# Moving the HGRN2 decay work and one PSUM read of the RG-LRU input between slots of an eight-core decoder layer

### What does this kernel compute?

```python
h = rms_norm(x, ln_gains[l, 0])
proj = h @ w_in[l]
(rg_x, sb_q, sb_k, sb_v, hg_q, hg_f, hg_i, hg_g, gate_a, gate_b, gate_c) = jnp.split(proj, split_points, axis=-1)
y_a = rg_lru(causal_depthwise_conv(rg_x, ...), ...)          # 512 wide
y_b = stick_breaking_attention(sb_q, sb_k, sb_v)             # 8 heads x 64
y_c = hgrn2_branch(hg_q, hg_f, hg_i, hg_g, lower_bounds[l], hgrn_norm[l])   # 4 heads x 128
merged = (sigmoid(gate_a) * (y_a @ w_branch[l, 0]) + sigmoid(gate_b) * (y_b @ w_branch[l, 1])
          + sigmoid(gate_c) * (y_c @ w_branch[l, 2]))
x = x + rms_norm(merged @ w_out[l], ln_gains[l, 1])
h2 = rms_norm(x, ln_gains[l, 2])
x = x + rms_norm(square(relu(h2 @ w_up[l])) @ w_down[l], ln_gains[l, 3])
```

### Which lines change?

The read of the RG group out of PSUM by VectorE leaves slot 6, where it stood between the subtractions and the second half of the forget chain, and goes to the head of slot 9. The seven levels begin one slot earlier (slot 8, RG's last, instead of 9), the decay sums of VectorE move from slot 9 to 7, their exponential and product from slot 14 to 12, the key transposes, the state and output products, the output norm and its transposes each one slot up. The number of products on constants that run ahead of the first weights grows from 8 to 12.

```diff
-S_OWN, S_DECAY, S_KDECAY = S_HQ + 3, S_HQ + 5, S_SQ
-S_LEVEL = [S_GATE[0], S_I, S_I + 1, S_I + 2, S_I + 3, S_SQ, S_GATE[1]]
-S_KD = [S_G, S_G, S_G + 1, S_G + 1]
+S_OWN, S_DECAY, S_KDECAY = S_HQ + 3, S_HQ + 3, S_I + 2
+S_LEVEL = [S_RG + 3, S_GATE[0], S_I, S_I + 1, S_I + 2, S_I + 3, S_SQ]
+S_KD = [S_GATE[1], S_GATE[1], S_G, S_G]
...
-S_KV = S_GATE[3]
+S_KV = S_GATE[2]
 S_ON = S_KV + 1
 S_OC = S_KV + 2
...
-WARM = 8
+WARM = 12
...
             for s in range(S_TAIL):
+
+                if s == S_RG + 4:
+                    read_full(S_RG + 3)
                 if s and SLOTS[s - 1][:2] == ("full", W_SK) and SLOTS[s - 1][4] == 3:
                     read_full(s - 1)
...
-                if s == S_R2[1]:
-                    read_full(S_RG + 3)
                 for i, pair in enumerate(HALVES):
                     if s == S_R2[i]:
```

### Where does the old version spend its time?

The page is one execution under the profiler, slowest core; times in us unless marked ns, Lnnn a source line. Parts: engine busy times, 40 slices in busy tenths (PEclk is TensorE's granted clock), DMA queues, the critical chain, the costliest instruction groups (busy, mean ns, idle before and its releaser), DMA issues.

```text
span 317.0 us, 3856 instructions; the slowest of 8 cores (310.3 to 317.0 us)
## 1 busy us (share of the span) xinstructions
PE 284.9 (90%) x1260; PEld 166.7 (53%) x1260; DVE 109.1 (34%) x150; ACT 118.2 (37%) x173; POOL 54.8 (17%) x65
## 2 busy tenths in 40 slices
PE   4999999974999979999999999998769999997663
PEld 4778678834777534677668866336223333331110
DVE  1596788268436583311021380511230000000002
ACT  3774499920100625362439735922011111100001
POOL 2237630305100320601324000410000000000000
PEclk9798898895899999999999999989997988999997
DMA  6999997039300599961994109999999999999971
GB/s 155 308 323 329 353 328 267 0 127 288 115 2 1 178 318 323 342 235 50 284 305 157 66 7 285 319 357 333 341 345 294 331 348 334 332 341 299 355 285 37
DMA packets 22052, 77.63 MB, mean 245 GB/s; under 512 B 2704, under 2 KB 2960, under 8 KB 22032
## 3 DMA queue, kind: packets, MB, share of 16 engines
q1 hardware_dynamic: 21888, 77.35, 74.7%
q10 hardware_dynamic: 144, 0.02, 0.1%
HBM read 77.10 MB, written 0.26 MB: 244 GB/s over the span
## 4 chain that ended last, share of the span: by engine, by line
PE 76%; DMA 7%; SPq 6%; DVE 5%; issue 3%; ACT 2%; POOL 1%; DVEq 0%; ACTq 0%; POOLq 0%
PE pown L1136 21%; PE pacc L1113 13%; PE pacc L1115 12%; PE pacc L1114 12%; SPq L362 6%; DMA arena<-in_wu 6%; PE pown L1126 4%; PE pown L1171 2%; DMA raw<-in_wu 2%; PE pside L1189 1%; PE pacc L1248 1%; PE pside L1261 1%; DVE lev_q L922 1%; PE pacc L1237 1%; PE pside L1208 1%
## 5 line engine op out<-in xcount | busy, mean ns | idle before, releaser
L1113 PE MATMUL pacc<-hhi,whi 128*128 128x512 f32 x96 | 42.7, 445 | 2.3 <-DVE wlo L825 2.1
L1115 PE MATMUL pacc<-hhi,wlo 128*128 128x512 f32 x96 | 39.7, 413 | 0.0
L1114 PE MATMUL pacc<-hlo,whi 128*128 128x512 f32 x96 | 39.3, 410 | 0.0
L398 POOL TENSOR_TENSOR wlo<-raw,whi 128x1024 fp32r<-128x1024 f32 x8 | 20.1, 2509 | 45.4 <-ACT whi L509 45.4
L1113 PE MATMUL pacc<-whi,hhi 128*128 128x512 f32 x64 | 26.4, 413 | 0.3 <-DVE arena L854 0.3
L1114 PE MATMUL pacc<-wlo,hhi 128*128 128x512 f32 x64 | 25.9, 405 | 0.0
L1115 PE MATMUL pacc<-whi,hlo 128*128 128x512 f32 x64 | 25.9, 404 | 0.0
L1077 DVE TENSOR_TENSOR arena<-pacc,gains 128x512 f32<-128x512 f32 x1 | 0.7, 692 | 68.8 <-ACT arena L782 68.8
L1113 PEld LDWEIGHTS pacc<-hhi,whi 128*128 128x128 f32 x96 | 19.4, 202 | 9.1 <-issue 5.4
L806 DVE TENSOR_TENSOR wlo<-raw,whi 128x1024 fp32r<-128x1024 f32 x9 | 11.9, 1318 | 30.4 <-ACT whi L509 30.4
L1114 PEld LDWEIGHTS pacc<-hlo,whi 128*128 128x128 f32 x96 | 19.5, 203 | 5.2 <-issue 1.4
(11 more groups left out here) (219 smaller groups left out, 409.8 us busy)
## 6 DMA issues: line engine op xcount, KB each, us to landing
raw<-in_wu SPq DMA_DIRECT2D x75, 512.0 KB, 11.9
arena<-in_wu SPq DMA_DIRECT2D x35, 512.0 KB, 18.6
late<-in_wu SPq DMA_DIRECT2D x28, 512.0 KB, 17.7
arena<-in_xt SPq DMA_DIRECT2D x3, 512.0 KB, 9.7
gains<-in_gains SPq DMA_DIRECT2D x1, 768.0 KB, 17.1
arena<-in_xt SPq DMA_DIRECT2D x2, 256.0 KB, 4.7
raw<-in_wu SPq DMA_DIRECT2D x2, 256.0 KB, 5.6
arena<-in_rgw SPq DMA_DIRECT2D x1, 512.0 KB, 19.4
```

The costliest lines, as they stand in the source:

```text
L398: g.tensor_tensor(wlo[:, F % RING], raw_tile(FULL_UNITS[F]), whi[:, F % RING].bitcast(F32), ALU.subtract).then_inc(lo_pool, 1)
L1113: mm(pacc[:, j], left[0], right[0], start=(k == 0), stop=False)
L1114: mm(pacc[:, j], left[0], right[1], start=False, stop=False)
L1115: last = mm(pacc[:, j], left[1], right[0], start=False, stop=(k == KT - 1))
```

### What were the times without the change?

| | before |
|---|---|
| time, median of 3 (lowest to highest) | 329.84 us (317.51 to 339.86) |
| the profiled execution: its own time | 318.56 us |
| its span on the slowest core (all cores) | 317.0 us (310.3 to 317.0) |
| TensorE products busy | 284.9 us (90%) |
| VectorE / ScalarE / GpSimd busy | 109.1 / 118.2 / 54.8 us |
| HBM read | 77.10 MB, 244 GB/s over the span |
| granted clock of the cores | 0.932 to 0.958 |

### Did it help?

Change in run time: +1.0%.

The changed kernel is slower by about 1%: 1.0104 times the kernel before, 95% interval 1.006 to 1.0147. The profiled execution took 320.99 us with a span of 319.4 us on its slowest core (315.5 to 319.4 over the cores), against 318.56 and 317.0 us before. In some executions the cores of one die, or of both, are granted a lower clock and the time is some per cent longer; ratios and times from here on are of executions without that, and a kernel that had no other is told by its undisturbed cores. About 7 us of gain had been forecast, and 3 us were lost.

The account below looks back on a forecast made before the run. TensorE was taken to bound the kernel where the change acts. Terms of 3.7 + 1.7 + 1.5 + 0.7 - 0.5, about 7 us, took 318 us to 311 us, with 305 to 322 in 8 of 10 cases.

Parts of the forecast that it names:

- The step that failed: Level 0's wait for the own chunk: of 6.2 us, 3.5 to 4 us are kept, since level 1 waits 2 to 3 us.
- The read of RG in the middle of the forget chain was what made the own chunk late: VectorE stands 8.52 us idle before the RG read, so the forget chain's second half starts only at 68.22 us.
- Level 0, moved up to the end of RG, would wait for nothing: Chain and scans end near 62 us instead of 73, GpSimd's copies near 65, so level 0 has no wait.
- Level 1 would wait 2 to 3 us: After RG: VectorE's queue around the 2.48 us read delays level 1, with only a gate slot of about 4 us as filler.
- A shorter stall would return 1.5 us of clock: After the stall, products ran at half the clock for about 5 us; a shorter stall returns about 1.5 us.
- Four more constant products would return 0 to 1.5 us: At the start, they fill the gap before the first weights, where granted clock was 0.68; 0 to 1.5 us back.
- The last level's 1.7 us would vanish: The last level's 1.7 us key product wait goes, as it no longer runs beside GpSimd's long decay product.
- the output norm would cost 0.5 us: One slot less between output products and output norm may cost half a microsecond at the first RG gate product.
- The tail shifts with V: The tail is fed by DMA that starts when V ends, so it shifts as a whole.
- strongest way to a slower kernel: VectorE's queue before level 1 and ScalarE's output norm before the gate copy stall TensorE, clock falls; near 325 us; slower: 0.07.

### Why the change made the kernel slower, and the forecast was wrong

The forecast was a gain of 7 us out of some 318; the kernel became slower by 1.0% (interval 0.6 to 1.5%).

Some names first. TensorE makes its products in groups: F, RG, I, K and V in this order, and the tail behind V. Between RG and I lies a gate slot of 16 products. VectorE has to read RG's results out of PSUM. It also runs the forget chain, which ends in scans, and the decay sums. The levels are small steps that VectorE prepares and TensorE finishes, one after the other; level 0 waits for copies of the core's own chunk, which GpSimd makes behind the scans.

The main cause is the place of VectorE's decay sums. They take 4.6 us (66.3 to 70.9 us), and the change put them, with a weight split of 1.2 us behind them, in front of the read of RG; the merge of level 0 and the subtraction of level 1 come behind that read. So level 1, which TensorE now meets after the gate slot and before I, was late by 3.1 us on the profiled core (1.9 to 4.8 over the cores), and I's first product came 13.4 us after RG's last instead of 10.8. With the decay sums alone put back behind the read, the rest of the change in place, level 1 waited 0.5 us and the kernel took 0.9971 times the time of before (0.9931 to 1.001) instead of 1.0104.

The step that failed is the one that kept 3.5 to 4 us of the 6.2 us that TensorE had waited for the own chunk: none of them was kept. Point by point:

- *The read of RG in the middle of the forget chain was what made the own chunk late.* Right. With that read alone moved, level 0 waited 0.7 us instead of 6.2, I's first product came 6.2 us earlier, and the kernel took 0.9892 times the time of before (0.9821 to 0.9962).
- *Level 0, moved up to the end of RG, would wait for nothing.* Wrong, and a second cause. It waited 3.9 us. The scans were expected to end near 62 us and the copies near 65, before RG's last product at 65.6; they were done at 66.2 and 67.8 us, 3.5 us after RG's last product on that core (64.3). Of that 2.1 us are GpSimd's weight split beside the scans: they took 4.47 us with it and 2.34 us without. The rest was in the estimate. Before the change the chain took 4.8 us (68.2 to 73.0) and the copies 2.0 us more (to 75.0), so from 59 us on they end near 64 and 66, not 62 and 65. And the estimate was read from a core that was done with RG at 65.6 us, where six of the eight were done at 62.6 to 63.6. Behind a gate slot of 3.65 us such a wait costs little, as the kernel with only the read moved shows with its 0.7 us. Moving the level ahead of the gate slot took away the work that covered the wait. That shows once the decay sums are out of the way: with these put back level 0 still waited 4.3 us and I's first product came 10.2 us after RG's last, against 4.8 us with only the read moved (up to I the two kernels differ in the place of the levels and in the constant products).
- *Level 1 would wait 2 to 3 us.* About right as a wait (3.1 us), but it came on top of 3.9 us at level 0: the sum counted 6.2 us as the price of before and 2 to 3 us as the whole price after, and it was 6.2 against 7.0. What sets the length of this stretch is VectorE's chain: on all eight cores I's first product came 11.4 to 11.8 us after the end of the scans, and neither level 0 nor the gate slot lies on that chain. By this chain a shorter wait at level 0 alone would only have made level 1 wait longer; the late scans count because they delay the decay sums and the read behind them. With the split taken off GpSimd, level 0 waited 1.6 to 2.1 us, level 1 up to 5.1 us, and I's first product came 1.7 us earlier.
- *A shorter stall would return 1.5 us of clock.* Wrong for this kernel. From I's first product to the read of I it took 26.3 us, 26.7 before, and the first 4.4 us of I were granted 0.50 to 0.67. With the decay sums put back, and level 1's wait gone with it, they were granted 1.00 and the stretch took 25.0 us. The gate slot was slower too (0.70 on the profiled core, 15 products in 5.17 us, where 16 products straight behind RG took 3.65 us in the kernel with only the read moved), but that cost nothing here, as level 1 came later still.
- *Four more constant products would return 0 to 1.5 us.* They did speed up the first products, from a spacing of 0.43 us to 0.23 on most cores, but the read of F began no earlier (39.5 us, and 39.3 us with the eight products again): TensorE then waited for weights. The term was worth nothing.
- *The last level's 1.7 us would vanish, and the output norm would cost 0.5 us.* The last level still waited 1.1 us, by the chain of work now behind a convolution step on VectorE, and the transposes behind the output norm waited 1.5 us, for a multiplication of VectorE that took 2.57 us beside a weight split of GpSimd, where it had taken 0.68 us before. From the read of I to that of K nothing was won: 61.7 us before, 61.8 us after, by the medians of the cores.
- *The tail shifts with V.* About right. V's read began 2.7 us later in the changed kernel, which is about 3.3 us slower (0.0104 of 318). With the decay sums put back it began 4.0 us earlier than that, and 4 us were won at the end. That the weight stream of the tail swallows what is won before it is refuted by that run. The shift is not exact: from V's read to the end the profiled executions took 128.0 us before, 129.4 with the change and 130.4 with the sums put back (medians of the cores), and the cause of that is open.

The forecast had named VectorE's queue ahead of level 1 as part of its strongest way to a slower kernel, near 325 us. That queue is what happened, at a smaller price.

The Trainium skill's page "SBUF — State Buffer", section "Who interferes with whom", says that a VectorE instruction with two inputs in SBUF contends with a GpSimd instruction that reads SBUF, and that issue order decides which of the two is blocked. The run with the split moved off GpSimd agrees that they contend: the scans, which have two such inputs, lost 2.1 of 4.47 us to a split of 2.67 us.

### What carries over to other kernels?

When a blocking read is taken out of a chain, look at what else the same edit puts in front of that read: on an engine that works in order, the next thing that waits behind it is late by all of it. And a step that waits for another engine belongs behind work that its own engine can do meanwhile; before moving it one slot up, ask what that slot was covering. Where one engine waits for another twice in a row, do not price the waits one by one: follow the other engine's chain to its end, because what is saved at the first wait can come back at the second.

### What was not expected of the hardware?

Instructions of VectorE took about 2 us longer beside a GpSimd weight split, in three places: two scans 4.47 us instead of 2.34, a multiplication of 64x512 2.57 us instead of 0.68, and one pass of the forget chain on 128x1024 3.43 us beside a split and 1.22 us without one. Only the first was tested by taking the split away.

The same wait did not bring the same clock. On seven cores of the changed kernel level 0 waited 3.9 us; the gate slot behind it was granted 1.00 on one of them and 0.58 to 0.76 on the other six. In the kernel with only the read moved, where the gate slot followed RG directly, it was granted 1.00 on all eight.
